# Order of two loads at the start of a hybrid decoder step: a weight slab and the memory's rows

### What is the reference?

```python
def mem_kv(mem, w_kv):
    kv = jnp.einsum('bmd,de->bme', mem, w_kv)
    return (kv[..., :D_X].reshape(B, N_MEM, H_X, DH_X),
            kv[..., D_X:].reshape(B, N_MEM, H_X, DH_X))

def trunk(x, mem_k, mem_v, ...):
    for i in range(DEPTH):
        if i % 2 == 0:
            proj = x @ a_w_in[j]
            mix, hist, S = gdn_mixer(proj[..., :IN_A - D_X], ...)
        ...
        xo = cross_attend(proj[..., -D_X:], mem_k[i], mem_v[i])
        h = jnp.concatenate([mix, xo], axis=-1) @ w_out[i]
        x = layer_norm(ALPHA * x + h, ln1_g[i], ln1_b[i])
        f = swiglu(...) if i % 2 == 0 else moe_swiglu(...)
        x = layer_norm(ALPHA * x + f, ln2_g[i], ln2_b[i])
```

### What does the change do?

The load of the memory's rows moves from ahead of the loop over the first mixer's slabs into that loop, behind the load of the slab ("in", 0, 6) and ahead of that of ("kv", 0). Both are issued by SyncE, on the same queue as before, and nothing else moves.

```diff
@@ -606,6 +606,8 @@
                     src, k, cols = w_in_source(what)
                     sp.dma_start(as_slab(ring[slot], k, cols), src).then_inc(landed[slot], 16)
+                    if what == ("in", 0, 6):
+                        sp.dma_start(memrows[0], a["mem_prompt"][0].rearrange("(t p) d -> p t d", p=P)).then_inc(sig("mem0_landed"), 16)
 
             def last_use(lay, slot):
@@ -625,7 +627,6 @@
             sp.dma_start(xrows[:, 0:TT, :], a["x_prompt"][0].rearrange("(t p) d -> p t d", p=P)).then_inc(sig("x_landed"), 16)
             sp.dma_start(xrows[0:NS, TT, :], a["x_sample"].rearrange("b t d -> (b t) d")).then_inc(sig("x_landed"), 16)
-            sp.dma_start(memrows[0], a["mem_prompt"][0].rearrange("(t p) d -> p t d", p=P)).then_inc(sig("mem0_landed"), 16)
             mixer_slabs(0)
```

### What did one profiled run look like?

How to read it: one execution, slowest core, us unless ns; L and a number is a source line. 1 busy time by engine, 2 the same in 40 slices (tenths; PEclk the granted TensorE clock), 3 DMA queues, 4 the chain that set the end, 5 groups by cost and what they waited for, 6 DMA issues and landing times.

```text
span 1783.8 us, 23355 instructions
## 1 busy us (share of the span) xinstructions
PE 1699.0 (95%) x8810; PEld 1418.8 (80%) x8811; DVE 1244.3 (70%) x1167; ACT 953.1 (53%) x833; POOL 109.7 (6%) x116
## 2 busy tenths in 40 slices
PE   7999898989999999979999999999999999999995
PEld 4687777779999967848888888888888888888873
DVE  2347445465565631448888888888888889888897
ACT  0334012143333232237777777777777777777763
POOL 3100252000000000010000000000000000000200
PEclk8999599989999999999999999999999999999998
DMA  6623102179877452359999999999999999999990
GB/s 224 223 96 135 57 9 64 58 262 322 290 270 202 147 193 84 120 190 337 383 362 394 371 366 397 365 373 383 364 395 371 366 399 364 374 385 375 385 382 28
DMA packets 217427, 484.50 MB, mean 272 GB/s; under 512 B 7606, under 2 KB 38475, under 8 KB 217315
## 3 DMA queue, kind: packets, MB, share of 16 engines
q1 hardware_dynamic: 205648, 439.99, 67.8%
q0 software_dynamic: 10880, 41.36, 6.7%
q10 hardware_dynamic: 830, 2.21, 0.3%
HBM read 452.43 MB, written 31.24 MB: 271 GB/s over the span
## 4 chain that ended last, share of the span: by engine, by line
PE 89%; DVE 6%; issue 3%; ACT 2%; DMA 0%; DVEq 0%; ACTq 0%; SPq 0%
PE ps L1903 85%; PE ps L1900 3%; DVE split_w L1264 2%; DVE sb L1264 1%; ACT split_w L1145 1%; DVE sb L1809 0%; ACT sb L1192 0%; DMA sb<-in_x_sample 0%; ACT sb L1209 0%; DVE sb L1875 0%; DVE sb L1883 0%; DVE sb L1884 0%; DVE sb L1593 0%; DVE sb L1800 0%; ACT sb L1054 0%
## 5 line engine op out<-in xcount | busy, mean ns | idle before, releaser
L1264 DVE TENSOR_TENSOR split_w<-half_slots,split_w 128x2048 fp32r<-128x2048 f32 x330 | 752.9, 2289 | 181.8 <-ACT split_w L1145 103.5
L1903 PE MATMUL ps<-split_w,split_xe 128*128 128x512 f32 x2688 | 636.9, 392 | 7.4 <-DVE split_w L1264 6.8
L1145 ACT ACTIVATE split_w<-half_slots 128x2048 fp32r<-128x2048 f32 x288 | 551.4, 1920 | 166.3 <-PE ps L1903 166.0
L1903 PEld LDWEIGHTS ps<-split_w,split_xe 128*128 128x128 f32 x2688 | 499.1, 188 | 115.3 <-DVE split_w L1264 11.5
L1903 PE MATMUL ps<-sb 128*128 128x264 f32 (+10 forms) x2120 | 447.9, 372 | 29.2 <-issue 7.3
L1903 PEld LDWEIGHTS ps<-sb 128*128 128x128 f32 (+6 forms) x2120 | 345.6, 201 | 122.7 <-issue 62.8
L1903 PE MATMUL ps<-split_w,split_he 128*128 128x512 f32 x1344 | 315.0, 390 | 3.0 <-DVE split_he L1264 3.0
L1903 PEld LDWEIGHTS ps<-split_w,split_he 128*128 128x128 f32 x1344 | 251.5, 188 | 56.0 <-DVE split_he L1264 4.1
L1903 PE MATMUL ps<-x_hi,split_w 128*128 128x264 f32 x896 | 164.0, 285 | 2.5 <-DVE x_lo L1264 2.5
L1903 PEld LDWEIGHTS ps<-x_hi,split_w 128*128 128x128 f32 x896 | 139.5, 190 | 2.9 <-issue 2.9
L1062 ACT ACTIVATE split_w<-half_slots 128x2048 fp32r<-128x2048 f32 x42 | 80.3, 1915 | 93.7 <-PE ps L1903 93.7
(11 more groups left out here) (229 smaller groups left out, 641.7 us busy)
## 6 DMA issues: line engine op xcount, KB each, us to landing
half_slots<-in_moe_w_gu SPq DMA_DIRECT2D x184, 1024.0 KB, 7.1
half_slots<-in_moe_w_down SPq DMA_DIRECT2D x104, 1024.0 KB, 7.4
late_half<-in_moe_w_gu SPq DMA_DIRECT2D x40, 1024.0 KB, 7.0
half_slots<-in_ffn_w_gu SPq DMA_DIRECT2D x28, 1024.0 KB, 7.1
half_slots<-in_ffn_w_down SPq DMA_DIRECT2D x14, 1024.0 KB, 6.3
sb<-in_a_w_in SPq DMA_DIRECT2D x6, 2048.0 KB, 8.5
sb<-in_w_out SPq DMA_DIRECT2D x4, 2048.0 KB, 7.7
x_sent_rows<-sb POOLq DMA_DIRECT2D x4, 2048.0 KB, 12.4
```

What stands on the lines that cost most here:

```text
L1145: act.activation(split_w[:, off % SPLITS, 0, :], halves[half], ACT.Copy).then_inc(sig("unit_hi"), 1)
L1264: return dve.tensor_tensor(o, x0, x1, op)
L1903: return pe.matmul(o, l, r, start=start, stop=stop)
```

### What were the times without the change?

| | us |
|---|---|
| median of 3 runs | 1787.81 |
| lowest, highest | 1787.52, 1792.59 |
| profiled execution, its own time | 1785.58 |
| its span in the profile | 1783.8 |
| TensorE busy (matmul) | 1699.0 (95% of the span) |
| VectorE busy | 1244.3 (70%) |
| ScalarE busy | 953.1 (53%) |
| chain that ended last, TensorE's share | 89% |

### What was expected?

TensorE was taken as the chain that sets the end, idle 3.73 us before its first projection. Landing 2.8 us plus clock 2.4 us gave 5.2 us, so 1782.6 us, range 1779.5 to 1786.0.

### Did it help?

Run time stayed within half a per cent, down by 0.24%.

| | before | after |
|---|---|---|
| median, us | 1788.36 (20 runs) | 1784.35 (20 runs) |
| lowest to highest, us | 1784.31 to 1795.05 | 1779.85 to 1790.18 |
| profiled execution: time / span, us | 1785.58 / 1783.8 | 1784.32 / 1782.6 |

The ratio is 0.9976, with a 95% interval of 0.9967 to 0.9984: of 1788.4 us that is 4.3 us, between 2.9 and 5.9. Single runs of one kernel spread over 10 us, so the 1.2 us between the two spans say nothing by themselves.

A forecast was written before the change was run, and what follows sets the result against it.

The forecast's parts named there:

- the first term of the sum, the landing: At TensorE's first projection: the slab, swapped with the memory's rows, lands near 11.6 us in place of 14.4, removing 2.8 us.
- The second term, the clock: At the first projection's 48 matmuls: with under 1 us of idleness the clock mostly stays up or returns sooner, 2.4 us.
- the estimate of 11.6: At the first projection: the slab should land near 11.6 us, about when x has been transposed and copied (11.0).
- if the clock is low nevertheless, 3 to 4 us are gained: At the start: if the clock falls despite the shorter idleness, the gain is some 3 to 4 us.
- The 7 us for a next dip avoided: After the start: if the clock also avoids its next dip, 7 us are gained.
- the slower outcome of 1791 us: At keys and values or later: shifted start lowers the clock for longer, costing over 2.8 us; some 1791 us; slower 0.03.
- Everything behind moves forward with it, little is lost later.: After the first projection: everything is released by TensorE's progress and moves forward with it, so little is lost later.

### Why was the prediction right, with one term too large?

The forecast was 1782.6 us, 5.2 us faster, with a range from 1779.5 to 1786.0. The kernel went from 1788.36 to 1784.35 us, 4.0 us faster, ratio 0.9976 (0.9967 to 0.9984). Direction and range hold, and the first term of the sum, the landing, was nearly right (2.45 us for 2.8). The second term, the clock, was mis-sized and its mechanism was told wrongly; that the total came out near owes something to the width of the range.

**Main cause.** TensorE gets its first weight slab sooner and starts sooner, and the whole program moves with it. In the traces the slab lands at 11.95 us in place of 14.38, and the first projection begins at 11.99 in place of 14.44. With the new order of the loads kept but TensorE made to wait for the memory's rows as well, so that it began at 14.8 us, the kernel took 1789.37 us, ratio 1.000 (0.9987 to 1.0013): the gain was gone. With 2048 KB more ahead of the slab, TensorE began 5.70 us later and the kernel took 5.9 us more (ratio 1.0033, 1.0022 to 1.0045). So the start of the first projection carries through to the end.

**"Slab and rows change places, 2.8 us."** Right in kind, and 2.45 us in the traces. The two loads are of nearly the same size (1072 and 1024 KB) and landed in the order in which they were issued. The Trainium skill, page "DMA: Bandwidth & Descriptors", section "Two DMAs through the same engine are not ordered", states that within one queue of one engine descriptors start in order, while completion is not ordered in that way; the landings at 11.95 and 14.5 us fit the first half. The landing came 0.35 us later than the estimate of 11.6, which left out that the slab is the larger: the rows' 9.7 us times 1072/1024 are 10.2, what the slab took. The copies of x end at 11.6 us, 0.6 later than before, since the transposes of x took 4.59 us in place of 4.07; an earlier landing would soon have gained nothing more.

**"In the idle stretch the clock falls; with the idleness gone it mostly stays up, 2.4 us."** This is the step that missed. In the kernel before the granted clock did read 0.50 from 13.2 to 20 us, and low clock did cost the projection 2.7 us (13.79 against the 11.05 that the same group took in the kernels whose clock was up). But in the kernel after there was no high clock to keep. Its rows from 15 to 16 and from 16 to 17 us (length, busy of PE, PEld, DVE, ACT, POOL with their counts, PEclk, DMA share, GB/s), and below them the kernel before from 15 to 16 us:

```profile
15.00:16.00 1.00, 1.00 (x4) 0.80 (x4) 0.00 (x0) 0.00 (x0) 0.84 (x3) 1.00 1.05 385
16.00:17.00 1.00, 1.00 (x6) 0.84 (x6) 0.00 (x0) 0.00 (x0) 0.84 (x3) 1.00 1.05 385
```

```profile
15.00:16.00 1.00, 1.00 (x4) 0.78 (x3) 0.00 (x0) 0.00 (x0) 0.84 (x3) 0.50 1.06 391
```

The two of the kernel after both read 1.00, yet the first holds 4 matmul records and the second 6; the kernel before also holds 4 and is recorded as 0.50. The column shows 1.00 wherever the trace has no record of the clock yet, and the first record of the kernel after is a rise at 15.5 us. Until then its matmuls ran at the pace of 1.2 GHz, the transposes of x too. These transposes in the kernel before, in the kernel after, and in the kernel after with surplus matmuls ahead of them:

```profile
6.64 4.07 PE L1900 MATMUL ps<-sb 128*128 128x128 f32 x24 [6.64 <-DMA sb<-in_x_sample]
```

```profile
6.72 4.59 PE L1901 MATMUL ps<-sb 128*128 128x128 f32 x24 [6.72 <-DMA sb<-in_x_sample]
```

```profile
8.71 2.50 PE L1902 MATMUL ps<-sb 128*128 128x128 f32 x24
```

In the profiled execution of the kernel before the clock rose at 9.8 us, within the transposes, and fell again at 13.2 in the idle stretch; in that of the kernel after it had not risen at all. So the projection's first 3.5 us ran at half rate, in place of 5.6 us, which gives (5.6 - 3.5) / 2 = 1.0 us; the group took 12.77 us in place of 13.79, the same 1.0. The kernels that gave TensorE surplus matmuls from 1.9 us on confirm it: their group took 11.05 us. The Trainium skill, page "TensorE: Matmul & The Clock Gate", Part 1, lists the idle state at 1.2 GHz as the default. The pace of the matmuls agrees; the profile's own 1.00 of the first microseconds does not, and the matmuls' pace decides.

This 1.0 us rests on single executions. In the two other kernels whose projection began late, at 14.8 us (held back) and at 20.1 us (2048 KB more ahead of it), the transposes took 4.59 us as well, so the 4.07 is not a mark of the old order, and the group took 13.32 and 13.76 us. Against these and the 13.79 of the kernel before, the kernel after gained between 0.55 and 1.0 us.

**The sum.** 2.45 + 1.0 = 3.5 us, against 4.0 us between the medians and an interval of 2.9 to 5.9 us. The forecast of 5.2 lies inside that interval too, so the median can't reject it; the trace of the start does. The forecast had also said that if the clock is low nevertheless, 3 to 4 us are gained, and that is nearer to what happened, though here the clock had not yet risen, where the forecast had it fall. The 7 us for a next dip avoided did not come, as the dip stayed, near 30 us (15.43 us for the 32 matmuls of keys and values in place of 15.67; 13.97 without the dip), nor did the slower outcome of 1791 us.

**"Everything behind moves forward with it, little is lost later."** Right for the work: at 95 us the kernel after is 3.71 us ahead, and no stage after it has a new wait. It hides how much single executions scatter: in the profiled pair the lead was 6.04 us at 192 us and 1.26 us at the end, by stretches at half clock between 170 and 400 us that fell differently on the same work. The medians of 20 runs each, not this pair, carry the result.

**What stays open.** A lead that came from the clock alone did not last in full. "Busy" is a kernel whose TensorE was given surplus matmuls from 1.9 us on, which brought its clock up:

| kernel | ahead of before at 50 us | median, us | ratio (95% interval) | mean granted clock, all runs |
|---|---|---|---|---|
| before (the 58 runs beside the experiments) | 0 | 1788.5 and 1788.1 | 1 | 0.9678 |
| old order, busy, the projection held up by it | 1.2 | 1791.59 | 1.0012 (0.9996 to 1.0028) | 0.9683 |
| old order, busy with fewer | 3.8 | 1789.19 | 1.0005 (0.9988 to 1.0022) | 0.9671 |
| after | 3.7 | 1784.35 | 0.9976 (0.9967 to 0.9984) | 0.9690 |
| new order, busy | 6.7 | 1784.13 | 0.9976 (0.9963 to 0.9990) | 0.9683 |
| new order, busy with fewer | 6.7 | 1783.84 | 0.9968 (0.9951 to 0.9985) | 0.9687 |

The old order with a lead of 3.8 us can have gained 2.1 us at most by its interval, and the one with 1.2 us 0.7 at most. One trace shows such a lead going in slower matmuls near 790 us (10.58 us for 12 of them against 7.68). The mean clocks point the same way. The busy kernels have no low stretch before 98 us in their traces, and all others have one of 3.4 us between 29 and 43 us, which alone is worth 0.001 of the mean; yet the means of the busy ones are no higher. So at least a part of a clock gained early is lost again, as far as the traces show it to later stretches at half rate. What makes it so, and whether all of it goes, stays open. Of the 3.5 us, then, the 2.45 of the landing are borne out by the runs. The 1.0 of the clock is seen in the trace of the start, and the median's gain (at least 2.9 us by its interval) fits it, but no run sets it apart at the end.

### What carries over to other kernels?

Look at the order of the first loads: what the first matmul needs goes ahead of what is needed 15 us later, and each megabyte ahead of it costs the time that it takes to land (here 2.4 to 2.9 us). In this kernel, whose chain is TensorE's, that time was still there at the end (5.70 us at the start, 5.9 in the total). Size the move by the next thing that the engine would wait for, here the copies of x at 11.6 us. Don't count a clock effect at the start as a gain at the end, and test a change of 4 us in 1788 over many runs: single runs of one kernel lay up to 10 us apart, and the slower ones had the lower mean clock (0.972 at 1779.85 us, 0.964 at 1790.18).

### What did the runs show of the hardware that was not expected?

- The PEclk column read 1.00 in microseconds in which matmuls ran at half rate (4 records per us, then 6, both at "1.00"). It can't be trusted ahead of its first record, which came at 15.5 us in the kernel after and as late as 25.7 us in the one that started last: the pace of the matmuls can.
- A busy TensorE was held at 1.2 GHz for long. In the kernel before, the granted clock was 0.50 from 177 to 211 us, and all eight traces have such a stretch of 27 to 34 us at that work. A part of it, with TensorE busy all the time:

```profile
178.00:188.00 10.00, 10.00 (x48) 10.00 (x49) 0.00 (x0) 0.00 (x0) 0.00 (x0) 0.50 0.79 265
```

- The dip of the clock near 33 us in the kernel before (near 30 in the kernel after) was absent in all four kernels that were kept busy from the start, at the same work: the 32 matmuls of keys and values took 13.97 us in place of 15.43 in the kernel after. Yet the two that had the new order ended within 0.6 us of the kernel after.
